# Mixer of a hybrid block: copies ahead of weight splits, squares between convolution stages, exponentials ahead of the convolution

## What was changed

On ScalarE the copy of the query banks is made ahead of the splits that stood before it; the two exponentials of the decay matrices are moved ahead of the tanh of the convolution; the squares of queries and keys are moved ahead of the third tanh, with one more split between. On VectorE the copies of `obT0` and of the key banks are made ahead of the splits, and the SiLU of one stream is done within the convolution of the next one.

```diff
 # ScalarE
                 for i, w in ((0, "zqT"), (2, "zvT")):
-                    result(w + s)
+                    if i:
+                        sp_.before(w + s)
+                    wait(act, full(w + s))
                     nc.scalar.activation(zg[i]..., pair(w + s)..., ACT.Copy).then_inc(sem(w), 1)
...
-                for i in range(3):
-                    sp_.before("ssq" + s, most=2 if i else 3)
-                    act.wait_ge(sem("conv"), 3 * g + i + 1)
-                    nc.scalar.activation(T_[f"zT{i}"][:, 0:1024], c[i], ACT.Tanh, scale=0.5).then_inc(sem("tconv"), 1)
                 wait(act, ("Dn", g + 1))
                 nc.scalar.activation(T_["Dm"], T_["Dm"], ACT.Exp, scale=-1.0).then_inc(sem("expD"), 1)
                 wait(act, ("DTn", g + 1))
                 nc.scalar.activation(T_["DT"], T_["DT"], ACT.Exp).then_inc(sem("expDT"), 1)
-                for i in range(2):
-                    act.wait_ge(sem("silu"), 3 * g + i + 1)
-                    nc.scalar.activation(T_[f"zT{i}"][:, 0:1024], c[i], ACT.Square).then_inc(sem("sq"), 1)
+                for i, most in enumerate((3, 2, 1)):
+                    sp_.before("ssq" + s, most=most)
+                    if i == 2:
+                        for j in range(2):
+                            act.wait_ge(sem("silu"), 3 * g + j + 1)
+                            nc.scalar.activation(T_[f"zT{j}"][:, 0:1024], c[j], ACT.Square).then_inc(sem("sq"), 1)
+                        sp_.before("ssq" + s, most=1)
+                    act.wait_ge(sem("conv"), 3 * g + i + 1)
+                    nc.scalar.activation(T_[f"zT{i}"][:, 0:1024], c[i], ACT.Tanh, scale=0.5).then_inc(sem("tconv"), 1)
 # VectorE
             for i in range(2):
-                if i:
-                    wait(dve, full(f"obT{i}"))
-                else:
-                    result(f"obT{i}")
+                wait(dve, full(f"obT{i}"))
...
-                result("zkT" + s)
+                wait(dve, full("zkT" + s))
                 nc.vector.tensor_copy(zg[1][:, :, TAPS - 1:], pair("zkT" + s)...).then_inc(sem("zkT"), 1)
...
+                def silu(w):
+                    dve.wait_ge(sem("tconv"), 3 * g + w + 1)
+                    stt(c[w], T_[f"zT{w}"][:, 0:1024], 1.0, c[w], ALU.add, ALU.mult).then_inc(sem("silu"), 1)
                 for w in range(3):
...
                         if k < TAPS - 1:
                             link(i)
+                        if w and k == 1:
+                            silu(w - 1)
                     i.then_inc(sem("conv"), 1)
-                for w in range(3):
-                    dve.wait_ge(sem("tconv"), 3 * g + w + 1)
-                    stt(c[w], T_[f"zT{w}"][:, 0:1024], 1.0, c[w], ALU.add, ALU.mult).then_inc(sem("silu"), 1)
+                silu(2)
```

## The program it belongs to

```python
def _layer(x, ...):
    h = _rmsnorm(x, norm_mix)
    z = h @ w_in                                   # 2048 x 11296
    aq, ak, av, az, abeta, aalpha, bq, bk, bv, bg, blr, mix_a, mix_b = _split_cols(z)
    qkv = silu(_causal_depthwise_conv(concat([aq, ak, av]), conv_a))
    aq, ak, av = split(qkv, 3)
    beta = sigmoid(abeta)
    g = -exp(a_log) * softplus(aalpha + dt_bias)
    oa = _gated_delta_rule(_l2norm(heads(aq)), _l2norm(heads(ak)), heads(av), beta, g)
    ...
    x = x + (sigmoid(mix_a) * ya + sigmoid(mix_b) * yb) @ w_out
    x = x + _hier_moe(_rmsnorm(x, norm_ffn), ...)
    return x

def _gated_delta_rule(q, k, v, beta, g):           # chunks of tokens
    gc = cumsum(g)
    decay = exp(where(causal, gc[..., :, None] - gc[..., None, :], -inf))
    a_strict = where(strict, (k * beta) @ k.T * decay, 0)
    t_mat = triangular_solve(eye + a_strict, eye)
    ...
```

## The kernel as it stood

| | before |
|---|---|
| median of three runs | 1803.4 us |
| the profiled execution's own time | 1797.45 us |
| its span in the trace | 1795.7 us |
| TensorE busy | 1726.4 us (96%) |
| VectorE busy | 675.6 us (38%) |
| ScalarE busy | 444.1 us (25%) |
| GpSimd busy | 169.6 us (9%) |
| chain that ended last | PE 72%, DMA 22%, DVE 2%, ACT 2% |
| HBM read | 534.42 MB, 299 GB/s over the span |

### Profiler output for the unedited kernel

How to read it: one execution, slowest core, us unless ns; L and a number is a source line. 1 busy time by engine, 2 the same in 40 slices (tenths; PEclk the granted TensorE clock), 3 DMA queues, 4 the chain that set the end, 5 groups by cost and what they waited for, 6 DMA issues and landing times.

```text
span 1795.7 us, 20998 instructions
## 1 busy us (share of the span) xinstructions
PE 1726.4 (96%) x8774; PEld 1104.3 (61%) x8774; DVE 675.6 (38%) x740; ACT 444.1 (25%) x483; POOL 169.6 (9%) x223
## 2 busy tenths in 40 slices
PE   9999999999999999999999999999999999999996
PEld 7888878888788888888544434443444443443342
DVE  5357767455744645543222202221122112220222
ACT  6344455325523433333100000000000000000002
POOL 4000042310051100000000000000000000000001
PEclk9999999999999999999999999999999999999999
DMA  8454535423533455658999999999999999999997
GB/s 262 145 168 161 164 118 187 141 94 118 171 111 105 137 188 187 225 174 321 369 419 429 427 428 429 428 429 429 428 429 428 429 428 428 428 429 428 428 425 298
DMA packets 95323, 537.41 MB, mean 299 GB/s; under 512 B 5836, under 2 KB 5900, under 8 KB 70044
## 3 DMA queue, kind: packets, MB, share of 16 engines
q1 hardware_dynamic: 94672, 535.85, 75.4%
q0 software_dynamic: 592, 0.69, 0.3%
HBM read 534.42 MB, written 2.10 MB: 299 GB/s over the span
## 4 chain that ended last, share of the span: by engine, by line
PE 72%; DMA 22%; DVE 2%; ACT 2%; issue 1%; POOL 0%; SPq 0%; DVEq 0%; ACTq 0%; POOLq 0%
DMA arena<-in_w 22%; PE psum L1994 13%; PE psum L1532 12%; PE psum L1534 12%; PE psum L1533 12%; PE psum L2021 9%; PE psum L1915 4%; PE psum L1754 1%; PE psum L1746 1%; PE psum L2039 1%; PE psum L2038 1%; PE psum L1646 1%; DVE w_lo L1044 1%; PE psum L1956 1%; PE psum L1757 0%
## 5 line engine op out<-in xcount | busy, mean ns | idle before, releaser
L1994 PE MATMUL psum<-arena 128*64 128x512 f32 x2048 | 458.8, 605 | 39.2 <-DMA arena<-in_w 38.5
L1994 PEld LDWEIGHTS psum<-arena 128*64 128x64 f32 x2048 | 148.1, 139 | 338.9 <-issue 288.0
L1044 DVE TENSOR_TENSOR w_lo<-arena,w_hi 128x2048 fp32r<-128x2048 f32 x119 | 273.2, 2298 | 194.1 <-ACT w_hi L711 184.1
L1532 PE MATMUL psum<-w_hi,hT_hi 128*128 128x512 f32 x824 | 332.1, 403 | 0.1
L1534 PE MATMUL psum<-w_hi,hT_lo 128*128 128x512 f32 x824 | 327.6, 398 | 0.0
L1533 PE MATMUL psum<-w_lo,hT_hi 128*128 128x512 f32 x824 | 327.6, 398 | 0.0
L711 ACT ACTIVATE w_hi<-arena 128x2048 fp32r<-128x2048 f32 x119 | 227.5, 1914 | 258.8 <-PE psum L1534 249.1
L2021 PE MATMUL psum<-arena 128*64 128x512 f32 x960 | 210.6, 594 | 3.4 <-DMA arena<-in_w 3.4
L1534 PEld LDWEIGHTS psum<-w_hi,hT_lo 128*128 128x128 f32 x824 | 155.8, 189 | 37.9
L1532 PEld LDWEIGHTS psum<-w_hi,hT_hi 128*128 128x128 f32 x824 | 156.1, 189 | 36.6 <-issue 0.9
L1533 PEld LDWEIGHTS psum<-w_lo,hT_hi 128*128 128x128 f32 x824 | 156.2, 190 | 35.7
(11 more groups left out here) (365 smaller groups left out, 1409.0 us busy)
## 6 DMA issues: line engine op xcount, KB each, us to landing
arena<-in_w SPq DMA_DIRECT2D x184, 2048.0 KB, 26.4
arena<-in_w_in SPq DMA_DIRECT2D x87, 1024.0 KB, 5.0
arena<-in_w_out SPq DMA_DIRECT2D x16, 1024.0 KB, 5.1
arena<-in_w SPq DMA_DIRECT2D x14, 1024.0 KB, 20.9
arena<-in_w_oa SPq DMA_DIRECT2D x8, 1024.0 KB, 5.0
arena<-in_w_ob SPq DMA_DIRECT2D x8, 1024.0 KB, 5.0
arena<-in_x SPq DMA_DIRECT2D x4, 1024.0 KB, 7.6
arena<-in_w SPq DMA_DIRECT2D x4, 512.0 KB, 15.7
```

The lines of the kernel that those rows point to most:

```text
L1044: tt(w_lo[x % RING_A], ringA[:, x % RING_A, :], w_hi[x % NSPLIT].bitcast(F32), ALU.subtract)\
L1532: mm(m_banks[m], lhs[0][:, k0 + k, ms], wh[:, cs], start=(start and k == 0), stop=False)
L1994: i = mm(bank(w)[e * CAP:(e + 1) * CAP, :], xeT[:, k, e * CAP:(e + 1) * CAP], src[e][:, (k % 8) * CB:(k % 8 + 1) * CB], start=(k == 0), st ...
```

## A guess before measuring

The prediction took TensorE to bound the mixer. From the profiled 1797.45 us it took 3 us of waits plus 1.7 us of clock, about 4.5 us, giving 1793 us, range 1787 to 1800 us.

## Measured

The edit cost 0.73% of the run time.

| | before | after |
|---|---|---|
| median | 1800.35 us | 1812.99 us |
| single runs after | | 1813.65, 1810.31, 1812.32, 1814.52 us |
| ratio after / before | | 1.0073, 95% interval 1.0052 to 1.0094 |
| profiled execution's own time | 1797.45 us | 1813.65 us |
| its span in the trace | 1795.7 us | 1811.9 us |

The median before is now of four runs: the three named at the start and one of 1797.29 us. One run of the kernel before took 5274.58 us; the ratio leaves it out. The change costs 0.7%, some 13 us.

The account below looks back on a forecast made before the run.

Parts of the forecast that it names:

- Within 2%: Whole kernel: no change by the measure of 2%, chance 0.97; faster by over 2% 0.01, slower by over 2% 0.02.
- The step that failed: In the mixer, no engine gets less work, so only moments when TensorE stands still come back, at most 4.2 us.
- The way to the other side: In both mixer groups TensorE runs out of split chunks twice, some 4.2 us each, about 1814 us; over 2% slower 0.02.
- this term: Mixer, 240 to 530 us: the squares' wait goes entirely, about half of the copies' 2.7 us; about 3 us back.
- The other term: Second group, around the squares' wait: 3.5 us of clock lost, even chance to go with that wait, 1.7 us counted.
- what the mixer gains reaches the end: Experts behind the mixer: paced by weight transfers whose buffers come free as it ends, so its gain should reach the end.

## Review

### Why the prediction was wrong

The prediction was 1793 us with a range of 1787 to 1800; the kernel took 1812.99 us, 1.0073 times the time before (1.0052 to 1.0094). "Within 2%" came true, but the direction did not.

**The main cause.** ScalarE's copy of the query banks was moved ahead of the splits (the high parts of weight chunks) and the evictions (finished blocks copied out of PSUM), and with it the wait for those banks. ScalarE works in order, so it stood idle for 17.2 us in the first group and 16.2 us in the second, and what the other engines needed next lay behind that wait: in the first group the eviction of the value block (TensorE waited 6.5 us), in the second the high parts without which VectorE could not get to the reading that frees a pair of banks (8.7 us). With this copy put back alone the kernel took 1797.06 us, 0.998 times the time before; so on top of the rest this one edit costs 1.0073 / 0.998 = 1.0093, some 17 us (15.9 us by the medians). With only the three copies moved (query, key and `obT0`), and the convolution as it was, it took 1815.96 us. With the eviction made ahead of the wait again it took 1804.8 us; the first wait was gone and the second unchanged.

The page "PSUM — Partial Sum Buffer" of the Trainium skill, section "Engine vs sequencer instructions", says that the queues of ScalarE and VectorE are strictly first in, first out; the 17.16 us idle in front of one copy of 1.03 us, with three splits and an eviction behind it, agree.

**The step that failed.** "No engine gets less work, so the change can give back only the moments in which TensorE stands still." This took the edit for copies that happen earlier, and put the waits that the new order makes at nothing. In the first group the query copy did not happen earlier: it started 255.09 us into the new trace and 253.46 us into the old, both times at once when the query transposes had ended, and the new execution had been 1.6 us late from its start. In the second group it started at once instead of 1.3 us after them, and the gain on offer was 0.8 us of TensorE's waiting. The splits and the eviction happened later in both: 6.5 + 8.7 = 15.2 us of new waits. The prediction summed the waits that the moved instructions ended and never asked what filled ScalarE's time ahead of the copy, and who needed it.

**The way to the other side.** The prediction named 1814 us as the outcome if it was wrong, close to what came, but from another mechanism: TensorE running out of split chunks, twice 4.2 us in each group. The wait was once in each group, in front of transposes and not of chunks. When the eviction was put ahead and the splits left behind, chunks waited only 0.6 us. The size was right by chance.

**What was right, and what was not.** The prediction expected some 3 us of TensorE's waits back: all 1.5 us for the squares ahead of their column sums, and half of the 1.9 us for the key copy and 0.8 us for the query copy. With the query copy put back and all else kept, the wait for the squares was gone, that for the key copy was 0.4 us, and that for the query copy stayed: 3.0 us back, with 0.2 us of a new wait. So this term was sized rightly, with its parts shared out otherwise. The time was then 0.998 times that before (0.9964 to 0.9995, 1 to 6 us less), where 4.5 us had been forecast for the whole change. The new order in and around the convolution alone measured 0.9999, no difference. VectorE's two copies (key and `obT0`), on top of that order, are worth 2.9 us (ten runs with and ten without them, 95% interval 0.5 to 5.3).

The other term gave the clock an even chance: in the second group 3.5 us were lost around and after the column sums, and 1.7 us were counted for their going with the wait for the squares. In the changed kernel 1.7 us of loss were left. With the query copy put back the wait was gone as well, and the loss was 3.4 us (a granted clock of 0.80 and 0.86 over 20 us, against 0.79 and 0.86 before). So the low clock there does not need that wait, and the 1.8 us in the changed kernel cannot be put down to it. In the first group the loss grew, from none to 3.4 us in both of these kernels.

The statement that what the mixer gains reaches the end held, for a loss: the first multiplication of the merge came 16.2 us later by its weight load (633.2 and 649.4 us), and the span ended 16.2 us later, of which 1.6 us had arisen before the stage in question, at the start.

**What stays open.** Why the first group's clock stays full after the column sums in the trace before and falls in those of the changed kernel and of all four variants. One trace of each kernel cannot tell the order of the work from chance. The runs on record speak rather for chance: over the whole span the granted clock averaged 0.988 in 25 further runs of the kernel before (0.984 to 0.991) and 0.988 in ten with the query copy put back, while the traced execution of the kernel before had 0.990. It is also open whether the splits alone make up the second group's 8.7 us: the chain of waits shows it, but no run moved them alone.

### What to carry to other kernels

On an engine that works in order, moving an instruction ahead moves its wait ahead too; look up how long the engine will stand there, and list everything behind it that another engine needs. First see whether the instruction was late at all: one that already starts when its operand is ready has nothing to gain. Where an engine has splits and evictions to make for others, those that are ready go ahead of a wait whose result is not, even if the copy behind is on the shorter path. A long list of small expected gains of the bounding engine says nothing on the waits that a new order makes.

### What the runs showed of the hardware

TensorE's granted clock fell to 0.50 (1.2 GHz) in a stretch in which the profile shows no idle time: after the 32 multiplications of one column each for the column sums (from 317.7 us, 4.0 us), it was 0.50 from 322 to 326 us of the changed kernel, with 4.00 us of 4.00 busy. It was 0.80 from 326 to 330 us and 1.00 (2.4 GHz) from 330 us on, during ordinary chunks. After the two new waits it was 0.50 as well, from 262 to 266 and from 460 to 464 us. The page "TensorE: Matmul & The Clock Gate" of the Trainium skill, section "What's actually happening", says that the clock is set by how busy the array has been of late. The two waits agree; after the column sums the clock fell although the profile shows the engine busy throughout, and the runs do not show why.

Runs of one kernel differ with this clock: of 25 runs of the kernel before, the fastest took 1794.77 us at a mean granted clock of 0.991 and the slowest 1804.7 us at 0.985.
